# Reordering the opening of a two-block transformer kernel: small transfers, row turns, the fourth weight tile and identity turns

### Which function is being tuned?

```python
def rmsnorm(x, g):
    xf = x.astype(jnp.float32)
    y = xf * lax.rsqrt(jnp.mean(xf * xf, axis=-1, keepdims=True) + EPS)
    return (y * g.astype(jnp.float32)).astype(x.dtype)

def even_mixer(h, layer, w_in, b_igate, b_fgate, conv_w, conv_b,
               lambda_q1, lambda_k1, lambda_q2, lambda_k2, da_head_g, ml_head_g, w_out):
    p = jnp.einsum('bsd,de->bse', h, w_in)
    da_q, da_k, da_v, da_z, ml_qk, ml_v, ml_i, ml_f, ml_o, ml_z = _split(p, EVEN_SIZES)
    lam = (jnp.exp(jnp.dot(lambda_q1, lambda_k1))
           - jnp.exp(jnp.dot(lambda_q2, lambda_k2)) + lam_init)
...
for l in range(DEPTH):
    hn = rmsnorm(h, pre_g)
    y = even_mixer(hn, l, *params) if l % 2 == 0 else odd_mixer(hn, *params)
    h = h + rmsnorm(y, post_g)
```

### What was edited?

- ScalarE: the 11 small transfers (rows of vectors, lambda vectors, gate biases) are issued behind roundings: the lambda vectors behind row 1, the others behind row 3. The first two weight tiles are rounded right behind rows 0 and 1. The fourth tile's rounding and the copy of the gates come ahead of the lambda's exponential.
- TensorE: 36 identity turns instead of 20 at the start, 8 more behind row 0 and 26 behind row 1. Only rows 0 and 1 are turned ahead of the first product; rows 2 and 3 are turned behind it.
- VectorE: the remainders of the first two tiles come ahead of the scaling of row 2, the fourth tile's ahead of the columns and the lambda.

```diff
--- before.py
+++ after.py
@@ -26,7 +26,8 @@
 MASKED = -1e30
 LAM_INIT = 0.8 - 0.6 * math.exp(-0.3 * 0)
 NSLOT = 4
-WARM = 20
+WARM = 36
+WARM_ROWS = (8, 26, 0, 0)
 AHEAD = 3
 
 
@@ -669,32 +670,30 @@
             act.activation(ms[:], half[:], ACT.Square)
             for t in range(NT):
                 square_row(0, t)
+            round_row(0, 0)
+            split(G_0)
+            round_row(0, 1)
+            split(G_0 + 1)
+            for j, v in enumerate((l0_lambda_q1, l0_lambda_k1, l0_lambda_q2, l0_lambda_k2)):
+                act.dma_start(lamv[:, j, :], v.rearrange("(a d) -> a d", a=1)).then_inc(S["first_in"], 16)
+            round_row(0, 2)
+            round_row(0, 3)
             for name, src in ROWS[0]:
                 a = col[name][1]
                 act.dma_start(vrow[a:a + src.shape[0], 0, :], src).then_inc(S["first_in"], 16)
-            round_row(0, 0)
-            for j, v in enumerate((l0_lambda_q1, l0_lambda_k1, l0_lambda_q2, l0_lambda_k2)):
-                act.dma_start(lamv[:, j, :], v.rearrange("(a d) -> a d", a=1)).then_inc(S["first_in"], 16)
-            round_row(0, 1)
-            split(G_0)
-            split(G_0 + 1)
-            round_row(0, 2)
             for j, v in enumerate((l0_b_igate, l0_b_fgate)):
                 act.dma_start(bif[:, j:j + 1], v.rearrange("(d a) -> d a", a=1)).then_inc(S["first_in"], 16)
-            round_row(0, 3)
             split(G_0 + 2)
             act.wait_ge(S["meta_in"], 32)
             act.activation(squares0[0:NM, :], mt[:], ACT.Square, scale=D ** -0.5,
                            accum_out=m_ms[:, 0:1]).then_inc(S["meta_step"], 1)
-
-            act.wait_ge(S["lam_step"], LAM_STEP["products"])
-            act.activation(lame[:], aux[:, 0, 8:10], ACT.Exp).then_inc(S["lam_step"], 1)
-
             split(G_0 + AHEAD)
             finished(G_0)
             act.activation(gate[:], pj[0:2 * HM, 0, :], ACT.Copy).then_inc(G["copied"], 1)
             act.wait_ge(G["copied"], 1)
             act.dma_start(gf[:], gate[HM:2 * HM, :]).then_inc(G["moved_f"], 16)
+            act.wait_ge(S["lam_step"], LAM_STEP["products"])
+            act.activation(lame[:], aux[:, 0, 8:10], ACT.Exp).then_inc(S["lam_step"], 1)
             act.wait_ge(S["meta_step"], SETUP_META["turned"])
             act.activation(x_hi[:, :, 0:NM], rb[:, 0, 0:KD * NM].rearrange("p (k t) -> p k t", k=KD),
                            ACT.Copy).then_inc(S["meta_step"], 1)
@@ -1296,19 +1295,28 @@
             pe.wait_ge(S["consts"], 1)
             for k in range(WARM):
                 pe.transpose(pj[:, 0, 0:P], ident[:], ident[:])
-            for t in range(NT):
-                if t == NT - 1:
-                    pe.wait_ge(*x_ready(0, 0))
+            def keep_turning(n):
+
+                for k in range(n):
+                    pe.transpose(pj[:, 0, 0:P], ident[:], ident[:])
+
+            halves0 = [slice(NM, NM + T // 2), slice(NM + T // 2, TF)]
+
+            def first_part(b, hf):
+                part(G_0 + b, pj[:, b, hf * (T // 2):(hf + 1) * (T // 2)], x_hi, x_lo, halves0[hf],
+                     tile_done if hf else None, start=(hf == 0))
+
+            for t in range(2):
                 turn_row(0, t)
-
+                keep_turning(WARM_ROWS[t])
             pe.wait_ge(*x_ready(0, 1))
-            halves0 = [slice(NM, NM + T // 2), slice(NM + T // 2, TF)]
-            for hf in range(2):
-                if hf:
-                    pe.wait_ge(*x_ready(0, NT - 1))
-                for b in range(2):
-                    part(G_0 + b, pj[:, b, hf * (T // 2):(hf + 1) * (T // 2)], x_hi, x_lo, halves0[hf],
-                         tile_done if hf else None, start=(hf == 0))
+            first_part(0, 0)
+            turn_row(0, 2)
+            turn_row(0, 3)
+            first_part(1, 0)
+            pe.wait_ge(*x_ready(0, NT - 1))
+            first_part(0, 1)
+            first_part(1, 1)
 
             pe.wait_ge(S["first_in"], 16 * N_FIRST_LOADS)
             pe.wait_ge(S["rows_in"], 16 * N_ROW_LOADS)
@@ -2019,10 +2027,10 @@
             scale_row(0, 0)
             scale_row(0, 1)
             rest_row(0, 0)
+            split(G_0)
+            rest_row(0, 1)
+            split(G_0 + 1)
             scale_row(0, 2)
-            rest_row(0, 1)
-            split(G_0)
-            split(G_0 + 1)
             scale_row(0, 3)
             rest_row(0, 2)
             rest_row(0, 3)
@@ -2031,6 +2039,7 @@
             dve.wait_ge(S["meta_step"], SETUP_META["power"])
             dve.scalar_tensor_tensor(xmeta[:], mt[:], m_ms[:, 1:2], gmeta[:], ALU.mult,
                                      ALU.mult).then_inc(S["meta_step"], 1)
+            split(G_0 + AHEAD)
             dve.wait_ge(S["turned"], 1)
             for r, n in enumerate(nrows):
                 ins = dve.tensor_copy(cols[r][:], tt[:, 0, r * P:r * P + n])
@@ -2050,7 +2059,6 @@
             dve.wait_ge(S["lam_step"], LAM_STEP["exp"])
             dve.scalar_tensor_tensor(lam[:], lame[:, 0:1], LAM_INIT, lame[:, 1:2], ALU.add,
                                      ALU.subtract).then_inc(S["lam_step"], 1)
-            split(G_0 + AHEAD)
             dve.wait_ge(S["meta_step"], SETUP_META["rounded"])
             raw_meta = rb[:, 0, KD * NM:2 * KD * NM].rearrange("p (k t) -> p k t", k=KD)
             dve.tensor_copy(hmf[:], raw_meta[:, :, A0:NM])
```

### Where does the old version spend its time?

The page is one execution under the profiler, slowest core; times in us unless marked ns, Lnnn a source line. Parts: engine busy times, 40 slices in busy tenths (PEclk is TensorE's granted clock), DMA queues, the critical chain, the costliest instruction groups (busy, mean ns, idle before and its releaser), DMA issues.

```text
span 2028.8 us, 30871 instructions
## 1 busy us (share of the span) xinstructions
PE 1975.9 (97%) x11878; PEld 1696.6 (84%) x11878; DVE 1059.1 (52%) x1618; ACT 737.3 (36%) x1158; POOL 64.2 (3%) x112
## 2 busy tenths in 40 slices
PE   7999998999999999999999999999999989999998
PEld 6777766788887888887899999999999789898886
DVE  4666666666525355552444545555566454444433
ACT  4333332333124233332335455555543242323222
POOL 2000000000002000000100000000000010000000
PEclk8999998999999999999999999999999989999999
DMA  5222212222233332223232222222222323332331
GB/s 160 76 63 70 62 52 63 64 72 72 84 114 90 98 94 83 83 92 115 72 95 73 77 70 84 64 83 65 72 72 75 93 63 104 88 98 88 100 102 52
DMA packets 244001, 167.24 MB, mean 82 GB/s; under 512 B 5293, under 2 KB 231701, under 8 KB 243910
## 3 DMA queue, kind: packets, MB, share of 16 engines
q1 hardware_dynamic: 242224, 160.98, 26.9%
q10 hardware_dynamic: 1286, 4.23, 0.7%
q0 software_dynamic: 400, 0.72, 0.1%
HBM read 163.81 MB, written 2.10 MB: 82 GB/s over the span
## 4 chain that ended last, share of the span: by engine, by line
PE 78%; issue 17%; DVE 3%; ACT 1%; DMA 0%; POOL 0%; ACTq 0%; SPq 0%; POOLq 0%; DVEq 0%
PE pj L1652 9%; PE pj L1654 9%; PE pj L1653 9%; PE pj L1205 5%; PE pj L1206 5%; PE pj L1204 5%; PE zz L1205 2%; PE zz L1204 2%; PE zz L1206 2%; PE pj L1261 2%; PE pj L1263 2%; PE pj L1262 2%; PE zz L1261 2%; PE zz L1263 2%; PE zz L1262 2%
## 5 line engine op out<-in xcount | busy, mean ns | idle before, releaser
L1973 DVE TENSOR_TENSOR w_lo<-raw,w_hi 128x1024 fp32r<-128x1024 f32 x299 | 365.3, 1222 | 302.0 <-ACT w_hi L626 298.4
L626 ACT ACTIVATE w_hi<-raw 128x1024 fp32r<-128x1024 f32 x299 | 314.6, 1053 | 212.3 <-PE tr L1263 139.9
L1652 PE MATMUL pj<-x_hi,w_hi 128*128 128x258 f32 (+1 forms) x1280 | 367.2, 287 | 0.0
L1653 PE MATMUL pj<-x_lo,w_hi 128*128 128x258 f32 (+1 forms) x1280 | 361.5, 282 | 0.0
L1654 PE MATMUL pj<-x_hi,w_lo 128*128 128x258 f32 (+1 forms) x1280 | 361.5, 282 | 0.0
L1204 PE MATMUL pj<-x_hi,w_hi 128*128 128x512 f32 x760 | 308.3, 406 | 1.7 <-ACT gate L695 1.7
L1205 PE MATMUL pj<-x_lo,w_hi 128*128 128x512 f32 x760 | 302.8, 398 | 0.0
L1206 PE MATMUL pj<-x_hi,w_lo 128*128 128x512 f32 x760 | 300.5, 395 | 0.0
L1653 PEld LDWEIGHTS pj<-x_lo,w_hi 128*128 128x128 f32 x1280 | 241.9, 189 | 0.8
L1652 PEld LDWEIGHTS pj<-x_hi,w_hi 128*128 128x128 f32 x1280 | 241.5, 189 | 1.1
L1654 PEld LDWEIGHTS pj<-x_hi,w_lo 128*128 128x128 f32 x1280 | 241.9, 189 | 0.0
(11 more groups left out here) (576 smaller groups left out, 3513.8 us busy)
## 6 DMA issues: line engine op xcount, KB each, us to landing
raw<-in_l_w_in_dram SPq DMA_DIRECT2D x113, 512.0 KB, 4.0
raw<-in_w_in_dram SPq DMA_DIRECT2D x64, 512.0 KB, 4.0
raw<-in_w_up_gate_dram SPq DMA_DIRECT2D x44, 512.0 KB, 3.8
raw<-in_l_w_out_dram SPq DMA_DIRECT2D x32, 512.0 KB, 3.4
raw<-in_w_down_dram SPq DMA_DIRECT2D x22, 512.0 KB, 3.3
raw<-in_w_proj_conv_dram SPq DMA_DIRECT2D x8, 512.0 KB, 3.8
raw<-in_w_proj_attn_dram SPq DMA_DIRECT2D x8, 512.0 KB, 3.7
raw<-in_w_out_dram SPq DMA_DIRECT2D x8, 512.0 KB, 3.3
```

Of the source, the lines that this page charges most:

```text
L626: act.activation(w_hi[:, slot], raw[:, slot], ACT.Copy).then_inc(hi_done, 1)
L1652: pe.matmul(dst, w_hi[:, slot, k, :], hi[:, k, tok], start=(k == 0), stop=False)
L1653: pe.matmul(dst, w_hi[:, slot, k, :], lo[:, k, tok], start=False, stop=False)
L1973: dve.tensor_tensor(w_lo[:, slot], raw[:, slot], w_hi[:, slot].bitcast(F32), ALU.subtract).then_inc(lo_done, 1)
```

### How long did it take before?

| | |
|---|---|
| time, median of 3 runs | 2030.8 us (2028.75 to 2033.08) |
| the profiled execution | 2030.55 us, span 2028.8 us |
| TensorE matmul busy | 1975.9 us, 97% of the span |
| VectorE, ScalarE, GpSimd busy | 1059.1, 737.3, 64.2 us |
| chain that ended last | PE 78%, issue 17%, DVE 3%, ACT 1% |
| mean granted TensorE clock | 0.987 |

### Did it help?

New time over old: 0.9960, so close to no change.

| | before | after |
|---|---|---|
| median, runs side by side | 2032.86 us (7 runs) | 2023.19 us (7 runs, 2021.07 to 2026.23) |
| the same again, later | 2030.94 us (10 runs) | 2024.62 us (6 runs, 2020.40 to 2026.67) |
| the profiled execution | 2030.55 us, span 2028.8 us | 2026.23 us, span 2024.5 us |
| mean granted TensorE clock | 0.987 | 0.990 |

The ratio is 0.9960 with a 95% interval of 0.9949 to 0.9971, and 0.9963 (0.9950 to 0.9976) the second time: the change makes the kernel faster by about 0.4%. The first set had a high median for the kernel before, 2032.86 us; in two other sets, of 31 and 10 runs, it was 2030.83 and 2030.94. Over all runs on record (48 and 13) the medians are 2030.90 and 2024.38 us, 6.5 us apart. The prediction was 2024.3 us.

A forecast was written before the change was run, and what follows sets the result against it. TensorE, busy 97% of the span, was taken as held by the opening's order, a low clock and one wait; 4.9 + 1.7 + 0.9 - 1.0 = 6.5 us gained gave 2024.3 us, range 2020.5 to 2028.5.

The forecast's parts named there:

- The opening: Start of the kernel: first product near 16.5 us instead of 22.07, parts and two turns ending near 29.6, 4.9 us gained.
- The wait for the copy of the gates: Before the next product after the parts: TensorE's 1.69 us wait for the gates' copy goes, 1.7 us gained.
- The clock of the next product: First six matmuls after that wait: up to 1.2 us returns if the clock holds, 0.9 us counted.
- The reserve of 1 us: Taken off the gain: 1 us for late small transfers and the lambda's chain behind the fourth remainder on VectorE.
- the prediction's condition: Opening: the 4.9 us hold if 36 turns end near 9.9 us and the added turns keep the clock up.
- The prediction's rival: Opening: clock falls anyway, 34 added turns at about 0.25 us delay first product to 22.6; about 2034 us; slower, chance 0.04.
- The prediction's last step: Everything behind the opening is bound by TensorE and should shift unchanged.

### Why the prediction came out: the order was the cause, the sum of its terms a little off

The main cause: TensorE's first product no longer stands behind the turns of rows 2 and 3. It started at 17.20 us instead of 22.07, with rows 2 and 3 turned behind it, and the four parts ended 4.13 us sooner (30.26 against 34.39). With rows 2 and 3 put ahead again on TensorE alone it started at 22.50, and 4.30 of the 5.72 us were gone that the changed kernel leads by when its loop over heads has its first product done. That run kept VectorE's new order, which scales row 2 late, so the 4.30 us hold this cost too. TensorE's new order without VectorE's was not run; in the trace of the kernel before the first weight remainder was done near 18.0 us (half of 2.35 us from 16.79), so an estimate from it is that TensorE's order alone would have brought the start from 22.07 to about 18.0.

**The opening, predicted at 4.9 us, measured at 4.1.** The prediction put the first product near 16.5 us, on the ground that the small transfers had held up the roundings by 0.9 us. Its own numbers, a remainder done near 18.0 less 0.9, give 17.1; the other 0.6 us it did not work out. The product started at 17.20, and this 0.7 us is nearly all that the opening fell short by. The step overlooked the weight tile. Rid of the transfers, ScalarE rounded row 0 at 11.42 instead of 12.56, but then waited 1.15 us for the first weight tile to land, and rounded it at 13.63, while in the kernel before it came to the tile later and shows no wait for it:

```profile
14.97 2.01 ACT L626 ACTIVATE w_hi<-raw 128x1024 fp32r<-128x1024 f32 x2
```

```profile
13.63 1.06 ACT L627 ACTIVATE w_hi<-raw 128x1024 fp32r<-128x1024 f32 x1 [1.15 <-DMA raw<-in_l_w_in_dram]
```

With the transfers put back early this rounding came 0.48 us later, not 0.9, and the lead shrank from 5.72 to 5.20 us; the rounding varies by almost as much, 13.29 to 13.73 us, between traces that wait for the tile. The trace of the kernel before gave the time at which ScalarE got to the tile, 14.97, but not when the tile was there. From the first product on the sum held: 13.06 us to the last matmul of the parts, where 13.1 had been put down for parts and turns, and the turns of rows 2 and 3 took 1.03 and 1.04 us.

**The wait for the copy of the gates, predicted at 1.7 us.** It is gone. With the lambda put ahead of the copy again TensorE waited exactly 1.69 us there, and 1.50 us of lead were lost.

**The clock of the next product, predicted to give 0.9 us back.** It gave nothing: this step failed. The prediction counted on most of the loss coming back once the wait was gone. But with the wait gone the clock still fell to 0.50 by 34 us, in the second microsecond of the product, and from that product's start to the copy of its result 7.44 us passed against 7.26 before. So the wait is not needed for the fall. In all eight traces the clock is at 0.5 somewhere between 32 and 42 us, and what stands ahead of the product in all of them is about 2 us of small work on TensorE: the turns of the vectors and of the meta tokens and the lambda's sums. Whether this work is the cause was not tested.

**The reserve of 1 us, for late transfers and for the lambda's chain, taken off the sum.** It wasn't needed: in the changed kernel 2.29 us lie between the last matmul of the parts and the loop's first product, where before, less the wait, it was 4.06 - 1.69 = 2.37. By luck this reserve of 1.0 us cancelled the 0.9 us of the step that failed, and so the sum came close: 6.5 us predicted, 5.72 and 5.64 us of lead in two traces, 6.3 and 9.7 us between the medians of two sets of runs and 6.5 us over all runs.

**The added turns.** The prediction made the whole opening depend on their holding the clock up, and on 36 of them ending near 9.9 us, when row 0 is scaled. They held the clock up (granted clock 1.00 from 10 to 17 us, 0.55 in the kernel before). They ended at 9.42 us in one trace of the changed kernel and only at 10.46 in the other, where row 0 was turned 0.29 us later, at no cost, as ScalarE still waited 1.21 us for the weight tile. And they matter less than the prediction's condition said: without them the kernel still took 2025.74 us, 5.1 less than before, with a lead of 4.53 us, because the first product starts as early and only its first 3.5 us run at 1.2 GHz. Added to the old order alone, they gave 0.27 us of lead and a ratio of 0.9996. The prediction's rival, that the added turns hold back the first product to 22.6 us, would have needed them to run at 0.25 us each; those behind row 1 took 3.00 / 26 = 0.115 us.

On this the Trainium skill, "TensorE: Matmul & The Clock Gate", section "Part 4: PE-mode transpose", says that the full clock does not engage for work in transpose mode. The trace differs, if these turns are what that sentence means; the profile lists them as plain matmuls against the identity and shows no mode. TensorE ran nothing but turns until 17.20 us, and from 10 to 17 us its clock stood at 1.00, where without the added ones it was 0.55 from 10 to 12 us. The measurement decides for these turns.

**What stays open.** The prediction's last step, that everything behind the opening shifts unchanged, failed in part. Behind the opening the lead of the changed kernel moves in steps, most of them of about 1.5 us, one for each place where the clock falls in one trace and not in the other. One of its two traces fell near 89 us, the other didn't (two stretches; the clock is the third number from the end):

```profile
88.00:92.00 4.00, 3.13 (x13) 2.94 (x14) 3.06 (x7) 1.96 (x6) 0.00 (x0) 0.58 0.13 29
```

```profile
88.00:92.00 4.00, 3.05 (x19) 2.69 (x20) 3.58 (x10) 1.96 (x7) 0.00 (x0) 1.00 0.12 28
```

The first trace ended with 4.35 us of lead, the second with 5.68, and the variant with early transfers, though it led by only 5.20 us in the opening, with 7.92. In these traces other falls go with the shift: both traces of the changed kernel fell near 720 and 1546 us, while the kernel before, and the old order with the added turns, fell near 1024 and 1500 us instead (two stretches of the changed kernel, then two of the kernel before):

```profile
720.00:723.00 3.00, 3.00 (x9) 2.34 (x8) 2.22 (x3) 0.00 (x0) 0.75 (x1) 0.51 0.80 212
1546.20:1549.00 2.80, 2.80 (x15) 2.80 (x14) 1.16 (x2) 1.58 (x2) 0.00 (x0) 0.50 0.36 136
```

```profile
1024.00:1028.00 4.00, 3.15 (x15) 3.15 (x16) 0.81 (x3) 0.24 (x1) 0.00 (x0) 0.57 0.00 0
1500.00:1503.00 3.00, 3.00 (x18) 3.00 (x17) 0.14 (x1) 0.44 (x1) 0.00 (x0) 0.61 0.61 175
```

These two pairs nearly cancel. The variant with early transfers had no fall near 89 us, and none near 1546 (clock 1.00 from 1540 to 1550). Single executions of the changed kernel lie between 2020.4 and 2026.7 us, of the kernel before between 2028.3 and 2033.7. The opening accounts for 5.7 us. Whether the rest (0.8 us of the 6.5 over all runs) is the chance of these falls, or the changed kernel meets fewer of them on average, was not settled. The Trainium skill, in the same page, section "What's actually happening", says that the same kernel shows a different number of slow matmuls at its start from one run to the next; the two traces of the changed kernel agree: the same 36 turns at the start took 5.46 us in one and 6.48 in the other.

### What carries over to other kernels?

In an opening ask of each engine what its first useful instruction really needs, and put everything else behind it on every engine at once: here VectorE's new order without TensorE's left the four parts ending at 34.58 us, no sooner than before (34.39), and with both they ended at 30.26. Idle time filled with dummy work to hold the clock up is worth what the work right behind it gains, 1.2 us here, and next to nothing (0.27 us) where a wait of 3.50 us follows the dummy work. Ahead of counting on an earlier start, look for the arrival of the data: a row that shows no wait tells that the data was there by then, not since when.

### What did the hardware show beside this?

- A fall of the clock costs about 1.5 us at most places in this kernel, and behind the same waits it may come in one execution and not in the next (near 89 us: 0.58 and 1.00 behind two waits of about 1 us).
- The 36 identity turns at the start took 5.46 us in one trace of the changed kernel and 6.48 in the other, 7.05 with the transfers early, although the profile gives a granted clock of 1.00 there. In the first 2 us the turns come 0.2 us apart (10 between 4 and 6 us), behind row 1 at the same figure 0.115 us: at the start the pace of the turns tells more than the granted clock.
